# First projection from x without its rms, first loads on one queue, another order of work, a split last tile

**Trace summary.** The page is one execution under the profiler, slowest core; times in us unless marked ns, Lnnn a source line. Parts: engine busy times, 40 slices in busy tenths (PEclk is TensorE's granted clock), DMA queues, the critical chain, the costliest instruction groups (busy, mean ns, idle before and its releaser), DMA issues.

```text
span 1065.2 us, 18291 instructions; the slowest of 8 cores (1056.7 to 1065.2 us)
## 1 busy us (share of the span) xinstructions
PE 1018.6 (96%) x5500; PEld 491.4 (46%) x5602; DVE 675.8 (63%) x1100; ACT 551.8 (52%) x1068; POOL 457.6 (43%) x631
## 2 busy tenths in 40 slices
PE   4989998999999999999999999999999999999995
PEld 1444554545444445644444445555444444444442
DVE  2677868766366555635898888999897333323334
ACT  3678677765233332323676667888665222222233
POOL 1435547555227433322643535655433333333332
PEclk9999999999999999999999999999999999999998
DMA  8953252699986798909871215921648365364322
GB/s 168 192 167 107 92 165 60 206 198 180 209 257 178 195 247 173 267 4 249 159 153 58 71 40 105 167 78 64 152 164 216 116 178 156 103 177 104 105 70 69
DMA packets 79487, 154.86 MB, mean 145 GB/s; under 512 B 40096, under 2 KB 47136, under 8 KB 75680
## 3 DMA queue, kind: packets, MB, share of 16 engines
q1 hardware_dynamic: 70320, 117.99, 36.7%
q0 software_dynamic: 9072, 35.72, 21.7%
HBM read 129.65 MB, written 51.10 MB: 170 GB/s over the span
## 4 chain that ended last, share of the span: by engine, by line
PE 79%; DMA 9%; issue 3%; POOL 3%; ACT 3%; DVE 3%; SPq 0%; POOLq 0%; DVEq 0%; ACTq 0%
PE bank L618 78%; DMA arena<-xpT 4%; DMA arena<-w_in 3%; POOL arena L568 2%; ACT arena L560 2%; DVE arena L583 2%; DMA arena<-w_a 1%; DMA arena<-st_h 1%; DVE arena L568 1%; PE bank L616 1%; ACT L560 1%; POOL arena L534 0%; DVE arena L589 0%; PE bank L626 0%; SPq L534 0%
## 5 line engine op out<-in xcount | busy, mean ns | idle before, releaser
L618 PE MATMUL bank<-arena 128*128 128x512 bf16 (+1 forms) x5232 | 1007.7, 351 | 32.1 <-ACT arena L560 13.5
L618 PEld LDWEIGHTS bank<-arena 128*128 128x128 bf16 x5334 | 477.7, 98 | 551.1 <-issue 49.4
L568 POOL TENSOR_TENSOR arena<-arena 128x512 bf16<-128x512 f32 (+8 forms) x460 | 387.5, 852 | 357.4 <-DVE arena L583 148.8
L583 DVE SCALAR_TENSOR_TENSOR arena<-bank,arena 128x511 f32<-128x511 f32 (+3 forms) x502 | 315.5, 657 | 60.7 <-PE bank L618 22.4
L560 ACT ACTIVATE arena<-arena 128x512 f32<-128x512 f32 (+9 forms) x316 | 208.2, 675 | 243.0 <-DVE arena L568 107.6
L560 ACT ACTIVATE arena<-bank 128x2 f32<-128x2 f32 (+4 forms) x404 | 140.4, 357 | 180.2 <-PE bank L618 139.1
L560 ACT ACTIVATE arena<-bank,arena 128x512 f32<-128x512 f32 (+1 forms) x264 | 183.9, 703 | 78.8 <-PE bank L618 75.3
L568 DVE TENSOR_TENSOR arena<-arena,bank 128x512 f32<-128x512 f32 (+1 forms) x105 | 68.2, 654 | 132.8 <-PE bank L618 116.7
L583 DVE SCALAR_TENSOR_TENSOR arena<-arena 128x512 bf16<-128x512 f32 (+5 forms) x128 | 113.3, 907 | 58.2 <-ACT arena L560 47.7
L583 DVE SCALAR_TENSOR_TENSOR arena<-arena,bank 128x512 f32<-128x512 f32 (+2 forms) x108 | 70.3, 655 | 78.4 <-ACT arena L560 54.6
L575 POOL TENSOR_SCALAR arena<-arena 128x1 f32<-128x1 f32 x68 | 19.5, 286 | 158.9 <-ACT arena L560 133.0
(11 more groups left out here) (23 smaller groups left out, 71.3 us busy)
## 6 DMA issues: line engine op xcount, KB each, us to landing
arena<-w_up POOLq DMA_DIRECT2D x22, 512.0 KB, 10.6
d_g<-arena SPq DMA_DIRECT2D x20, 512.0 KB, 4.1
arena<-d_g SPq DMA_DIRECT2D x20, 512.0 KB, 7.7
arena<-w_in POOLq DMA_DIRECT2D x8, 1024.0 KB, 18.4
arena<-xp SPq DMA_DIRECT2D x16, 512.0 KB, 7.9
d_h<-arena SPq DMA_DIRECT2D x16, 512.0 KB, 6.9
arena<-d_h SPq DMA_DIRECT2D x16, 512.0 KB, 5.2
y_p<-arena SPq DMA_DIRECT2D x15, 512.0 KB, 3.1
```

The source lines that it names most:

```text
L568: return self.g.op(eng, lambda e: e.tensor_tensor(out=_rv(out), in0=_rv(a), in1=_rv(b), op=op), reads, writes, dur)
L583: return self.g.op("dve", lambda e: e.scalar_tensor_tensor(out=_rv(out), in0=_rv(a), scalar=s, in1=_rv(b), op0=op0, op1=op1), reads, write ...
L618: r = e.matmul(_rv(out), l, rh, start=st, stop=sp)
```

**Starting point.**

| | before |
|---|---|
| median of three executions | 1064.63 us (1063.22 to 1202.86) |
| the profiled execution's own time / its span | 1066.88 us / 1065.2 us |
| spans of the eight cores | 1056.7 to 1065.2 us |
| TensorE (PE) busy | 1018.6 us, 96% |
| VectorE / ScalarE / GpSimd busy | 675.8 / 551.8 / 457.6 us |
| PE in the chain that ended last | 79% |
| DMA in that chain | 9% |

**Task.**

```python
def rmsnorm(x, w):
    xf = x.astype(jnp.float32)
    return (xf * lax.rsqrt(jnp.mean(xf * xf, axis=-1, keepdims=True) + EPS) * w).astype(x.dtype)

xn = rmsnorm(x, norm_mix_w)                    # x: (T, 1024) per sequence
z = xn @ w_in                                  # (1024, 5120)
q_pre, f_pre, i_in, og, u_pre, v_pre, g_a, g_b = split(z)
fg = lb + (1.0 - lb) * sigmoid(f_pre)          # 4 heads of 128
o_rec, s_new = hgrn2_recurrence(silu(q_pre), 1.0 - fg, i_in, log(fg), s_hgrn)
...                                            # gated branch A, spatial branch B, merge, w_o
h = x + mix
h = h + conv_ffn(rmsnorm(h, norm_ffn_w))       # width 2816, w_up, conv of 3, GELU gate, w_down
h = h + sigmoid(rmsnorm(h, norm_ple_w) @ w_ple_gate) * (p @ w_ple_proj)
y = rmsnorm(h, final_norm_w)
```

**Change tried.** The four pieces of the first quad's x move from SyncE's queue to GpSimd's, ahead of the weights, and the weights lose their gate. For the first quad each piece of x is also multiplied by the norm weight alone into a bf16 copy (`raw`). The f and q projections of heads 0 and 1 read that copy, and VectorE multiplies their PSUM results by the factor `rs` before the tanh. The second quad's x is gated on one weight load fewer (`prev[4]` for `prev[5]`). The last tile's second half is cut in two pieces of 256 columns, its adds write the tanh buffer, the sums of squares are added in another way, and the scaling and store of the tile before it are put into its end. `ORDER` grows from about 110 entries to several hundred, and the scheduler's estimates change (a start time of the DMA, a shared cost of VectorE and GpSimd, per-engine slack).

```diff
@@ ORDER: all entries replaced, several hundred in place of about 110
@@ schedule()
-        now = 0.0
+        now = DMA_FIRST
-        SLACK = {"pe": 60.0, "act": 60.0, "dve": 60.0, "pool": 60.0, "sp": 20.0}
+        SLACK = {e: (20.0 if e == "sp" else 60.0) + ORDER.get(("slack", e), 0) for e in ENGS}
+                if o.dual:
+                    a, b = shared["pool" if e == "dve" else "dve"]
+                    dur += 0.8 * max(0.0, min(b, st + dur) - max(a, st))
+                    shared[e] = (st, st + dur)
@@ norm_in()
-                x_loads.append(E.load(xv_, src[:, k2 * 2:(k2 + 1) * 2, :], [x], P * nt * 8, extra=gate))
+                x_loads.append(E.load(xv_, src[:, k2 * 2:(k2 + 1) * 2, :], [x], P * nt * 8, extra=gate,
+                                      eng="pool" if u == 0 else "sp"))
+        if u == 0:
+            xb = pXN.new()
+            xbv = xb.ap.rearrange("p (k t) -> p k t", k=8)
+            raw.append((xb, xbv))
-            if u == 0 and k2 == 3:
-                E.act(sqv[:, 0], xv_[:, 0], AF.Square, [x], [(sq, 0)], psum=False)
-                E.tt(sqv[:, 1], xv_[:, 1], xv_[:, 1], ALU.mult, [x], [(sq, 1)])
-            else:
-                E.act(sqv, xv_, AF.Square, [x], [sq], psum=False)
+            E.act(sqv, xv_, AF.Square, [x], [sq], psum=False)
+            if u == 0:
+                for k in (2 * k2, 2 * k2 + 1):
+                    E.ts(xbv[:, k, :], xv_[:, k % 2, :], early[:, 8 + k:9 + k], None, ALU.mult, None, [x, early],
+                         [(xb, k)], rate=1.6)
+        if u == 0:
+            raw.append(rs)
@@ weights
-                  extra=[x_loads[1]])
+                  extra=[] if h < NFREE else GATE_W)            # NFREE = 1, GATE_W = []
-        prev.append(wload(t, t.ap, r2(w_in[bi]), 2 * 1024 * 1024, extra=[x_loads[1]]))
+        prev.append(wload(t, t.ap, r2(w_in[bi]), 2 * 1024 * 1024, extra=GATE_W))
-    X1_GATE = prev[5]
+    X1_GATE = prev[4]
@@ unit_1a()                                                     # NRAW = 2
+            first = q == 0 and h < NRAW
+            XT, XV = raw[0] if first else (xn, xv)
-                for dk in range(8):
-                    E.mms([(p.f(), W[:, 0, dk, :], xv[:, dk, :], dk == 0, dk == 7)], [TW, (xn, dk)], [p])
+                for k2 in range(4):
+                    E.mms([(p.f(), W[:, 0, dk, :], XV[:, dk, :], dk == 0, dk == 7) for dk in (2 * k2, 2 * k2 + 1)],
+                          [TW, (XT, 2 * k2), (XT, 2 * k2 + 1)], [p])
-            E.act(tf.ap, p.f(), AF.Tanh, [p], [tf], scale=-0.5)
+            if first:
+                E.tt(tf.ap, p.f(), raw[1].ap, ALU.mult, [p, raw[1]], [tf])
+                E.act(tf.ap, tf.ap, AF.Tanh, [tf], [tf], scale=-0.5, psum=False)
+            else:
+                E.act(tf.ap, p.f(), AF.Tanh, [p], [tf], scale=-0.5)
-            E.act(tq.ap, p.f(), AF.Tanh, [p], [tq], scale=0.5)
-            E.stt(tq.ap, tq.ap, 1.0, p.f(), ALU.add, ALU.mult, [tq, p], [tq])
+            if first:
+                qn = pTG.new()
+                E.tt(qn.ap, p.f(), raw[1].ap, ALU.mult, [p, raw[1]], [qn])
+                E.act(tq.ap, qn.ap, AF.Tanh, [qn], [tq], scale=0.5, psum=False)
+                E.stt(tq.ap, tq.ap, 1.0, qn.ap, ALU.add, ALU.mult, [tq, qn], [tq])
+            else:
+                ...
@@ end_tile()
-        hv = [slice(0, 512), slice(512, 1024)]
+        pcs = [(0, 512, 0), (512, 768, 1), (768, 1024, 1)]
+        for n, (lo, hi, hf) in enumerate(pcs):
+            p = g.ps()
+            group(p, 0, hi - lo, [(hT[:, k * P:(k + 1) * P], vPg[:, k, lo:hi]) for k in range(8)], [tPg, hT])
+            E.act(tgs[n][:, 0:hi - lo], p.f(0, hi - lo), AF.Tanh, [p, (st, 1)], [tgs[n]], scale=st[:, 1:2])
...
+            add = E.tt(tg, tg, h[:, lo:hi], ALU.add, [(h, hf), tgs[n]], [tgs[n]])
+            sq = E.act(jk[:, lo:hi], tg, AF.Square, [tgs[n]], [(jk, hf), (st, 2 + n)], accum=st[:, 2 + n:3 + n],
...
+        held.pop()(sq)                                          # scaling and store of the tile before
+        E.act(hf_[:, 0:512], hf_[:, 0:512], AF.Copy, [(hf_, 0), (st, 7)], [(hf_, 0)], scale=st[:, 7:8], psum=False)
```

More of the change, by code:

```diff
@@ L35 @@
 DMA_LAT = 1600.0
+DMA_FIRST = 2700.0
 TABLE_NS = 1300.0
@@ L44 @@
 ORDER = {
[17 rows of a table removed]
[76 rows of a table added]
+    ("rs0", "pool"): -300, ("slack", "act"): -20, ("slack", "pe"): -40, ("slack", "pool"): 40, ("u00", "act"): 300,
[29 rows of a table added]
 }
@@ L66 @@
     __slots__ = ("idx", "eng", "fn", "deps", "dur", "tset", "dma", "is_out", "ps", "nd", "succ",
-                 "ready", "start", "end", "tok", "seen", "prio", "pkt", "left", "part")
+                 "ready", "start", "end", "tok", "seen", "prio", "pkt", "left", "part", "dual")
 class Tile:
@@ L210, in op @@
         o.part = self.part
+        o.dual = False
         o.pkt = min(16384, max(512, dma // P))
@@ L274, in schedule @@
         sets = set(TABLES)
+        shared = {"dve": (0.0, 0.0), "pool": (0.0, 0.0)}
         cold = -1.0
         queues = {"sp": collections.deque(), "pool": collections.deque()}
-        now = 0.0
+        now = DMA_FIRST
         order = {p: i for i, p in enumerate(self.pstiles)}
@@ L357, in schedule @@
                     if o.tset and not (sets & o.tset):
-                        pen = 3500.0 - (s - o.ready)
+                        pen = 3500.0 + 10 * ORDER.get("pen", 0) - (s - o.ready)
                         key = s + (TABLE_NS if pen < TABLE_NS else pen)
@@ L476, in emit @@
         ends.sort(key=lambda x: x[0])
[L477 to L480, removed]
+        spo = [o for o in self.seq if o.eng == "sp"]
+        at = max(range(len(spo) - 6, len(spo)), key=lambda i: spo[i].start - spo[i - 1].start)
+        early = [(sem, val) for t, sem, val in ends if t < spo[at - 1].start - 3000.0]
+        lists["sp"].insert(at, (early, None, None))
+        lists["sp"].append(([(sem, val) for t, sem, val in ends if t >= spo[at - 1].start - 3000.0], None, None))
         self.n_waits = {e: sum(len(x[0]) for x in lists[e]) for e in ENGS}
@@ L564, in tt @@
         n = _free(out)
-        dur = (n + 151) / 0.96 if eng == "dve" else (200 + 2.1 * n if n != 256 else 820.0)
+        dur = (n + 151) / 0.96 if eng == "dve" else 200 + (2.1 if n != 256 else 1.6) * n
         if op == ALU.pow:
             dur = 590.0
-        return self.g.op(eng, lambda e: e.tensor_tensor(out=_rv(out), in0=_rv(a), in1=_rv(b), op=op), reads, writes,
-                         dur)
+        o = self.g.op(eng, lambda e: e.tensor_tensor(out=_rv(out), in0=_rv(a), in1=_rv(b), op=op), reads, writes, dur)
+        o.dual = n >= 128 and not callable(a) and not callable(b)
+        return o
     def ts(self, out, a, s1, s2, op0, op1, reads, writes, eng="dve", rate=1.0):
@@ L574, in ts @@
         if op1 is None:
[L575 to L578, removed]
+            o = self.g.op(eng, lambda e: e.tensor_scalar(out=_rv(out), in0=_rv(a), scalar1=s1, scalar2=None,
+                                                         op0=op0), reads, writes, dur)
+        else:
+            o = self.g.op(eng, lambda e: e.tensor_scalar(out=_rv(out), in0=_rv(a), scalar1=s1, scalar2=s2, op0=op0,
+                                                         op1=op1), reads, writes, dur)
+        o.dual = n >= 128 and eng == "dve" and not callable(a)
+        return o
     def stt(self, out, a, s, b, op0, op1, reads, writes):
@@ L582, in stt @@
         dur = (n + 151) / 0.96 + (0 if isinstance(s, float) else 54)
-        return self.g.op("dve", lambda e: e.scalar_tensor_tensor(out=_rv(out), in0=_rv(a), scalar=s, in1=_rv(b),
-                                                                 op0=op0, op1=op1), reads, writes, dur)
+        o = self.g.op("dve", lambda e: e.scalar_tensor_tensor(out=_rv(out), in0=_rv(a), scalar=s, in1=_rv(b),
+                                                              op0=op0, op1=op1), reads, writes, dur)
+        o.dual = n >= 128 and not callable(a) and not callable(b)
+        return o
     def cp(self, out, a, reads, writes, eng="dve", rate=1.0):
@@ L598, in op_scan @@
     def op_scan(self, out, d0, d1, reads, writes):
-        return self.g.op("dve", lambda e: e.tensor_tensor_scan(out=out, data0=d0, data1=d1, initial=0.0, op0=ALU.mult,
-                                                               op1=ALU.add), reads, writes, 1225.0)
+        o = self.g.op("dve", lambda e: e.tensor_tensor_scan(out=out, data0=d0, data1=d1, initial=0.0, op0=ALU.mult,
+                                                            op1=ALU.add), reads, writes, 1225.0)
+        o.dual = True
+        return o
     def memset(self, ap, v, writes, eng="dve"):
@@ L777, in _build @@
     x_loads = []
+    raw = []
     rs_ops = []
@@ L792, in _build @@
     ld(early, c_early, P * 144 * 4, shift=-40)
+    g.part = "x0"
     xns = {0: norm_in(0)}
     wfq = []
-    last = x_loads[0]
+    NFREE = 1
+    GATE_W = []
     prev = []
@@ L820, in _build @@
     E.act(lnh.ap, lnh.ap, AF.Ln, [lnh], [lnh])
```

(100 more changed lines are left out.)

**Estimate beforehand.** The prediction took TensorE, busy 96% of the span, to bound the kernel. Start 3 us, end 1.5 us and middle 4 us summed to 8.5 us, making 1056 us, between 1047 and 1064 us.

**After the run.** About level: a run takes 0.46% less time than it did.

| | before | after |
|---|---|---|
| median time | 1064.32 us | 1059.78 us |
| ratio after / before, 95% interval | | 0.9954 (0.9942 to 0.9967) |
| median of the eight cores' spans, profiled execution | 1060.3 us | 1054.2 us |
| slowest core's span, profiled execution | 1065.2 us | 1057.9 us |

The account below looks back on a forecast made before the run.

Parts of the forecast that it names:

- The order: Middle, 110 to 500 us: the new order may close a quarter to a third of TensorE's idle time, 4 us.
- The start: First projection leaves the chain through the factor and starts near 15 us, paced by TensorE: 4 us, counted as 3 us.
- The end: After the last tanh: halving the last piece shortens four steps, 1 us, with perhaps 0.5 us from the store.
- The other side: Start: x and weights on one queue land later, first projection near 20 us, new holes, 1070 us; no separate chance given.

**Why the prediction was right, and where its sum was not.**

The prediction was 1056 us, between 1047 and 1064 us, from a start worth 3 us, an end worth 1.5 us and a new order worth 4 us in the middle. The kernel went from 1064.3 us to 1059.8 us: the direction and the range held, and so did the reason given, that TensorE bounds the kernel and only its lost time can be won. Lost time up to a moment is here that moment less the matmul work begun by then, reckoned at 2.4 GHz, so that idle time and half clock both count. The work is 993.9 us before and after, and the median core lost 54.6 us before and 48.5 us after, up to 1030 us. The gain is 4.5 us and not the 8.5 us of the sum, and that it lies in the range owes something to luck. On the median core the sum left out a loss of 4.5 us from 25 to 60 us and a gain of 4.9 us from 60 to 110 us, which nearly cancel.

**Main cause.** The new order of work, as the scheduler laid it for the new operations and loads, takes TensorE's waits out of the first stage: from 60 to 185 us TensorE loses 5.3 us where it lost 16.2 us, 10.9 us less (here and below, differences of the eight cores' medians). Runs that kept an order and changed something else show it: with the new loads put into the old order alone, 15.9 us are lost there and the time is 1065.6 us, no gain; with the early start taken out of the new order 5.6 us are lost, with the second quad's x late again 6.5 us. The early start and the early x were not taken out together, and the first x's queue and the weights' gate were not put back in the new order. Moving two groups in TensorE's order alone put the wait on other groups and made the kernel slower (1068.4 us), which points to the joint order of TensorE, VectorE, ScalarE and GpSimd without proving it. Which entry or which estimate of the scheduler does it was not taken apart.

**The order was put at 4 us, a quarter to a third of the idle time from 110 to 500 us.** Mis-sized, and most of the gain lay elsewhere. By the measure that the prediction used, idle time on the slowest core, the stretch gave 6.1 us: idle 6.3 us before and 3.2 us after from 110 to 200 us, then 6.6 us and 3.6 us from 200 to 500 us. But the second figure was that core's own, with 29 matmul records missing in the stretch; cores 1 and 4 of the same execution idled 1.9 and 1.8 us there. By the medians of all cores the time lost falls by 3.5 us from 110 to 200 us and rises by about 1 us from 200 to 500 us: 2.5 us. Most of what the order brings lies ahead, from 60 to 110 us, where 1.9 us are lost in place of 6.8 us, and the sum did not look there.

Nor did it look for new waits. Ahead of 60 us, three waits for GpSimd's and VectorE's small operations between 41 and 46 us (3.6 us idle on the slowest core), and the fall of the granted clock behind them, take back more than the early start had won: 3.2 us ahead at 25 us, 1.3 us behind at 60 us. Six of the other seven cores waited there too, for GpSimd and ScalarE. From 185 to 260 us the kernel after loses 7.5 us against 4.1 us, on the slowest core a wait of 2.9 us for the load of the B branch's out weights among it:

```profile
PE bank L723 <- DMA arena<-w_b: 2.9, 1, 2.9
```

With the 3.2 us of the start, the 10.9 us and these losses, 6.1 us are left on the median core of the two profiled executions. Over the timed runs the median core went from 1059.95 to 1054.85 us, 5.1 us. The kernel's time is that of the slowest of eight, and the wait for those weights was not the same on all of them: 0.6 to 3.5 us. The two cores that waited longest (3.5 and 2.9 us) also ran at 1.2 GHz for 3.4 us behind it, and they were the second slowest and the slowest of that execution.

**The start was put at 4 us, of which 3 us would stay.** The mechanism was right, but it named one of two limits. On the slowest core the first projection left the chain through the factor, and its eight matmuls take 3.4 us instead of 4.9 us. On four of the eight cores, though, it had been waiting for head 0's weights, which came behind their gate, and there the lifted gate is needed as well. With the new loads alone all eight cores waited for the factor, and nothing was won. The 32 matmuls that read the copy need head 1's weights too, for their second half, which the prediction did not say. The projection was to start near 15 us and started at 16.64 us on the slowest core (17.35 us before), since the weights behind x landed only then. The size was near at first and smaller in the end: 3.2 us less are lost at 25 us, but putting the wait for the products back cost 1.8 us of time (1061.6 us), with the loss 2.3 us higher at 25 us. Later loads did take a little back, as was expected: near 33 us, five of the eight cores wait 0.4 to 1.7 us for the next weights.

**The end was put at 1.5 us and brought nothing.** On the slowest core, from the last matmul's end to the end of the last square, it took 3.60 us before and 2.65 us after, the 1 us that was forecast. But the sum of three squares now ends in an addition and a power on GpSimd that wait behind another addition: from the last square to the factor 1.31 us became 2.03 us. From the last scaling to the end it took 5.3 us before and 5.6 us after, so nothing is left: 11.8 us of the median core's span lie outside TensorE's work and its loss up to 1030 us, before and after.

**The other side** was put at 1070 us, by a first projection at 20 us and new holes. The projection came earlier, and the holes came, near 40 and 245 us, but smaller in sum than those that went. What the prediction did not see is how much the parts hang on each other: with the second quad's x gated as before, the slowest core's TensorE stands still for 5.5 us at 53 us in the new order, and the gain is gone (1065.5 us). With the new order left out, the rest of the change took 1092.0 us, and the new order alone took 1085.5 us, both laid anew from entries made for the other kernel.

**What to carry to other kernels.**

Where every engine runs a fixed order, an earlier load or a shorter chain is worth only what the order can use: here the loads were worth nothing in the old order, and one of them 5.7 us in the new one. Count TensorE's lost time along the kernel, not only its end, and compare it at a few moments: here it showed gains that were handed back later, and which stretch parts the kernels. Read it on all cores: the slowest core's rows showed neither the wait for the weights at the start nor how little the others idle from 200 to 500 us. A wait that names one engine may be the lag of several; before moving one instruction, look at whether the next ones would have been ready.

**What the runs showed of the hardware that was not expected.**

GpSimd and VectorE held each other up. In the kernel before, GpSimd's and VectorE's timelines from 166 to 172 us:

```profile
166.93 1.95 POOL L568 TENSOR_TENSOR arena<-arena 128x512 f32<-128x512 f32 x1 [0.20 <-POOL arena L568]
168.81 2.50 POOL L589 COPY arena<-arena 128x1 f32<-128x1 f32 x3
...
171.44 0.18 POOL L589 COPY arena<-arena 128x1 f32<-128x1 f32 x1
```
```profile
167.97 1.99 DVE L599 TENSOR_TENSOR_SCAN arena<-arena 128x512 f32<-128x512 f32 x1
...
170.12 1.21 DVE L599 TENSOR_TENSOR_SCAN arena<-arena 128x512 f32<-128x512 f32 x1
```

A scan that takes 1.21 us took 1.99 us beside GpSimd's product. Copies of one column take 0.18 us when alone; of the three that took 2.50 us together, the two that met a scan took 1.12 and 1.13 us. The product ended at 168.88 us, and 1.21 us later is 170.09 us; the slow scan ended at 169.96 us, as if it had begun only then; that it waited so is inferred from these times. The Trainium skill, page "SBUF — State Buffer", section "SBUF: two separate sides", says that a VectorE operation with two SBUF inputs and a GpSimd operation that reads SBUF take turns on a shared port for whole instructions. This trace agrees. Some 4 us behind this stretch, from 176.3 to 179.0 us, TensorE of the kernel before waited 2.7 us for GpSimd; how much of that wait comes from the slow scan and copies was not measured.

A queue shared with the weights made x land a little later. On the slowest cores the last piece of x was used at 12.73 us from SyncE's queue and at 13.31 us from GpSimd's; over the eight cores it was 11.83 to 13.02 us and 12.78 to 13.69 us. The Trainium skill, page "Trainium Kernel Development and Optimization", section "Key Constraints", says that the queues of several engines run on the same 16 DMA engines, and that issuing from several saves issue time alone. The small difference is in line with that, but the weights were issued 6.7 us earlier at the same time, and no run here changes the queue alone.

Small holes were followed by a second cost. Where TensorE stood still for 3.6 us in three pieces between 41 and 46 us, the granted clock was at 1.2 GHz for 3.4 us from 46.5 us on, in the same core; a mean of 0.66 stands in the window above. That is 1.7 us more at half speed. Seven of the eight cores of the kernel after have such a spell in the first 60 us and none from 60 to 185 us. In the kernel before, six of the eight had theirs between 176 and 183 us, beside the wait for GpSimd. So on five of these six, 1.7 us of what was won from 60 to 185 us is a spell that moved ahead of 60 us.
